# The table casts of an encoder layer: pieces cut into 256 rows, even rows first

## The chip, the cores and the metric

One Trainium2 chip, all 8 of its cores. Each core runs the same program on one of the 8 batch elements, 2048 tokens of 1024 numbers; nothing is exchanged between them. The metric is the device time of the slowest core in microseconds (us). A core has TensorE (matmul), VectorE (DVE), ScalarE (ACT), GpSimd (POOL), SyncE (SP) and 16 DMA engines.

## The reference

A layer with three parts. What matters here is the second, a product-key expert layer (PEER) with 16384 experts, whose two tables `u_tab` and `v_tab` have 16384 x 1024 numbers each:

```
h  = x + W_out [ RMSNorm(MLA(n)) || RMSNorm(DilatedSWA(n)) ],   n = RMSNorm(x)
h  = h + PEER(RMSNorm(h))
h  = h + sigmoid(RMSNorm(h) W_g) * (p W_p);  output RMSNorm(h)

PEER: per token and head the 16 best of 128 x 128 experts (eidx) and their softmax g
    a = gelu(einsum('td,thkd->thk', xc, u_tab[ec]))
    return einsum('thk,thkd->td', gc * a, v_tab[ec])
```

## The kernel before

The tokens are worked on in four blocks of 512 (`NB = 4`). The stages follow each other: input projections of all blocks (up to about 190 us), the dilated attention in 80 units (`DU`, to about 370 us), the latent attention in 256 units (to about 840 us) with the output projection of finished blocks and the expert choice ("route") of block 0 beside it, and then the expert layer.

The expert layer doesn't gather. It multiplies every token with all 16384 rows of u, applies the gelu, multiplies by a matrix of gates that is zero where an expert wasn't chosen, and multiplies by v. One pass over the tables serves one block of 512 tokens, so there are four passes. A pass has 128 ticks (`TICKS`). Tick n of the first product (`hstep`, L910) uses 128 experts of u, and tick m of the second (`ystep`, L925) half a piece of v. In the first pass the first 48 ticks of u run ahead (`AHEAD`), while block 3 is still finished; then u and v ticks alternate, v 17 ticks behind u. Beside each pass run the route of the next block and the last part (p) of the block before.

The tables come as float32, and TensorE takes bfloat16. POOL therefore issues 128 **casts**: DMAs from the float32 tables `u_d` and `v_d` in device memory to the bfloat16 copies `u16_d` and `v16_d`, also in device memory, 64 pieces of 256 rows x 1024 each for u and v. Piece c is read as 1 MB and written as 512 KB. The order is 8 of u, 8 of v, and so on (`CASTS`). Only DMAs issued by POOL convert types here. The function `cast` lets cast c go when cast c-2 has landed. Its calls in POOL's program follow other engines' progress: 8 casts during the projections, one per four units of the dilated attention (20), one per four units of the latent attention (64), and the rest one per three ticks of the second product. Between them POOL loads masks and weights and casts three groups of weights (`w16_d`, 2 MB written each).

SP's queue issues all loads of table pieces, in one written order (`ORDER`). `load_u(n)` brings 128 rows of u for tick n, three ticks ahead; `load_v(k)` brings a v piece for two ticks, three pieces ahead. In the first pass each waits until the cast of its piece has landed, and everything behind it in SP's queue waits too:

```
        def load_u(n):
            ...
            if n < TICKS:
                c = NCAST["u", n // 2]
                e.wait_ge(sig(f"cast{c % 8}", 16), c)
```

The later three passes read the finished copies. The matrix of gates (`gm`) is written to device memory by ACT's queue in packets of 512 bytes and read back by SP's.

Of the kernel before, what the change touches and what calls it, by code (L numbers as in the profile page):

```python
# [245 lines left out]
def build_pass(table, strict):  # L246
# [4 lines left out]
    def sig(name, step=1):  # L251
        if name not in sigs:
            sigs[name] = Sig(es.enter_context(nc.semaphore(name)), name, table, step)
        return sigs[name]

    def din(name, shape, dt=F32):
        return nc.dram_tensor(name, list(shape), dt, kind="ExternalInput").ap()

    def dint(name, shape, dt=BF16):
        return nc.dram_tensor(name, list(shape), dt, kind="Internal").ap()  # L260
# [11 lines left out]
    u_d = din("peer_u", [64, 256, 1024])  # L272
    v_d = din("peer_v", [64, 256, 1024])
# [10 lines left out]
    u16_d = dint("u16", [64, 256, 1024])  # L284
    v16_d = dint("v16", [64, 256, 1024])
# [305 lines left out]
    @block.gpsimd  # L591
    def _(h):
        e = Eng(h, strict)

        def load(name, key, out, in_):
            sig(name, 16).then_inc(h.dma_start(out=out, in_=in_), key)

        for g in range(6):
            h.dma_start(out=wcq[g].rearrange("p c m -> p (c m)"), in_=wfm_d[g]).then_inc(sig(f"wf{g // 3}", 16).sem, 16)
        load("wv", 0, wv_sb.rearrange("p c m -> p (c m)"), wv_d[:, :])  # L600
        h.dma_start(out=rotm, in_=rotm_d[:, :]).then_inc(sig("c_rot", 16).sem, 16)
        h.dma_start(out=ident, in_=ident_d[:, :]).then_inc(sig("c_rot", 16).sem, 16)
        for g in range(8):
            h.dma_start(out=wqk[g].rearrange("p c m -> p (c m)"), in_=wfm_d[6 + g]).then_inc(sig(f"wf{2 + g // 4}", 16).sem, 16)
        h.dma_start(out=iota2.rearrange("p i t -> p (i t)"), in_=iota2_d[:, :]).then_inc(sig("c_late", 16).sem, 16)
        h.dma_start(out=lkc.rearrange("p x a h -> p (x a h)"), in_=lkc_d[:, :]).then_inc(sig("c_late", 16).sem, 16)
        h.dma_start(out=keysT, in_=keys_d[:, :]).then_inc(sig("c_late", 16).sem, 16)
        h.dma_start(out=wk_sb.rearrange("p c m -> p (c m)"), in_=wk_d[:, :]).then_inc(sig("c_late", 16).sem, 16)
        h.dma_start(out=wv2_sb.rearrange("p c m -> p (c m)"), in_=wv2_d[:, :]).then_inc(sig("c_late", 16).sem, 16)
        casts = list(range(len(CASTS)))  # L610

        def cast(k):
            for _ in range(k):
                if casts:
                    c = casts.pop(0)
                    kind, n = CASTS[c]
                    if c >= 2:
                        e.wait_ge(sig(f"cast{(c - 2) % 8}", 16), c - 2)
                    load(f"cast{c % 8}", c, (u16_d if kind == "u" else v16_d)[n], (u_d if kind == "u" else v_d)[n])

        for b, gs_ in ((1, ("q1", "k1")), (2, ("cq1", "krs", "q1", "q3", "k1", "k3"))):
            for g in gs_:
                e.wait_ge(sig("pj"), (g, b))
                cast(1)
        e.wait_ge(sig("pj"), ("k3", 2))
        e.wait_ge(sig("pjv"), (15,))
        load("c_mask", 0, masks, masks_d[:, :])
        e.wait_ge(sig("qkT"), ("k3", 3))
        load("wuq", 0, wuq.rearrange("p c h m -> p (c h m)"), wuq_d[:, :])
        for n in range(len(DU)):  # L630
            if n in (9, 41):
                g = n // 32
                e.wait_ge(sig("DS"), n)
                load(f"w16{g}", 0, w16_d[8 * g:8 * g + 8], w3_d[8 * g:8 * g + 8])
            if n % 4 == 3:
                e.wait_ge(sig("DS"), n)
                cast(1)
        for n in range(256):
            if n == 30:
                e.wait_ge(sig("S"), n)  # L640
                load("w162", 0, w16_d[16:24], w3_d[16:24])
            if n % 4 == 0:
                e.wait_ge(sig("S"), n)
                cast(1)
        e.wait_ge(sig("pv"), 255)
        e.wait_ge(sig("xnm"), (3, 7))
        e.wait_ge(sig("h2s1", 16), 3)
        load("wpp", 0, wpp.rearrange("p j c m -> p (j c m)"), wpp_d[:, :])
        load("pt", 0, pT, pT_d[0])
        for m in range(TICKS):  # L650
            if m % 3 == 0 and casts:
                e.wait_ge(sig("Y"), m)
                cast(1)
        for b in range(1, NB):
            e.wait_ge(sig("pp"), (b - 1, 7))
            load("pt", b, pT, pT_d[b])
# [1111 lines left out]
```

## Time and profile before

| | us |
|---|---|
| median of 3 runs | 3297.25 |
| lowest and highest | 3293.54, 3298.15 |
| the profiled execution | 3299.79 |
| its span on the slowest core (2) | 3297.9 |
| spans of the other cores | 3267.2 to 3296.0 |

The span goes from a core's first to its last instruction. Engine shares are busy time over the span. In the DMA views, q0 is the queue of POOL, whose DMAs are called software_dynamic, q1 that of SP and q10 that of ACT; each has packets, MB written, and the time that its packets took as a share of the 16 DMA engines' time in the stretch. The time to landing of an issue goes from the issue on the engine's queue to the last byte. A name such as u<-peer_u is a cast (out<-in), s_all<-u a load of a table piece into on-chip memory.

### The profile page before, as it was taken

To read this page: it belongs to the slowest core of one execution; us is meant where nothing else is said; L and a number is where in the kernel's file an instruction comes from. 1 tells how busy PE (TensorE), PEld (TensorE's weight loads), DVE (VectorE), ACT (ScalarE), POOL (GpSimd) and SP (SyncE) were. 2 spreads that over 40 slices of the span, in tenths; PEclk is the share of its full clock that TensorE was granted. 3 is DMA by queue.
4 is the path that set the end of the run, shared out by engine and by line. 5 is a ranking of instruction groups with operands and counts; after the bars stand their busy time and mean duration, and the time that the engine had idled before them with its cause. 6 is when DMAs were issued, how large, how long until landed. Compare 5 with 4: busy or idle time off the path is not lost.

```text
span 3297.9 us, 51577 instructions; the slowest of 8 cores (3267.2 to 3297.9 us)
## 1 busy us (share of the span) xinstructions
PE 2707.1 (82%) x15720; PEld 1308.3 (40%) x16008; DVE 2028.2 (61%) x5366; ACT 1346.7 (41%) x2507; POOL 79.9 (2%) x164
## 2 busy tenths in 40 slices
PE   5877775767656778888998898899899889999996
PEld 2336332333323334444444444344444434444442
DVE  5546422868677588886488887448888742233334
ACT  4559884777635123334233334323343432221222
POOL 1000000000000000000000000000000000000000
PEclk9988898989888899999999999999999999999998
DMA  8379998897767789999656676475666646655652
GB/s 175 72 167 109 142 116 164 112 154 145 179 166 178 178 207 221 222 228 213 204 174 188 187 215 192 135 238 168 198 192 205 190 156 221 191 189 177 200 168 68
DMA packets 289961, 577.38 MB, mean 175 GB/s; under 512 B 20320, under 2 KB 157920, under 8 KB 276576
## 3 DMA queue, kind: packets, MB, share of 16 engines
q1 hardware_dynamic: 149088, 424.83, 42.8%
q0 software_dynamic: 8512, 82.13, 19.8%
q10 hardware_dynamic: 132096, 67.11, 7.9%
q8 instruction: 139, 2.28, 0.3%
q14 instruction: 126, 1.03, 0.1%
HBM read 564.88 MB, written 164.63 MB: 221 GB/s over the span
## 4 chain that ended last, share of the span: by engine, by line
PE 47%; DVE 26%; issue 9%; DMA 9%; ACT 7%; SPq 1%; DVEq 1%; ACTq 1%; another core or an unknown queue 0%
PE p_all L910 17%; DVE s_all L1237 17%; PE p_all L925 16%; ACT s_all L978 7%; DMA s_all<-u 3%; PE p_all L897 2%; PE p_all L939 2%; PE p_all L680 2%; DVE s_all L1240 2%; DMA s_all<-w 2%; PE p_all L871 1%; DVE s_all L1455 1%; DVE s_all L1451 1%; DVE s_all L1457 1%; PE p_all L821 1%
## 5 line engine op out<-in xcount | busy, mean ns | idle before, releaser
L978 ACT ACTIVATE s_all<-p_all 128x256 bf16<-128x256 f32 (+5 forms) x2196 | 1148.3, 577 | 1800.3 <-PE p_all L910 945.1
L1237 DVE TENSOR_TENSOR s_all<-s_all 128x1024 bf16<-128x1024 bf16 (+11 forms) x1436 | 1117.0, 795 | 515.0 <-ACT s_all L978 358.1
L910 PE MATMUL p_all<-s_all 128*128 128x512 bf16 x3985 | 990.8, 390 | 52.0 <-DMA s_all<-u 42.7
L925 PE MATMUL p_all<-s_all 128*128 128x512 bf16 x4005 | 972.3, 384 | 44.2 <-DVE s_all L1237 23.3
L925 PEld LDWEIGHTS p_all<-s_all 128*128 128x128 bf16 x4096 | 404.2, 99 | 540.3 <-issue 72.6
L910 PEld LDWEIGHTS p_all<-s_all 128*128 128x128 bf16 x4096 | 398.0, 100 | 507.2 <-issue 96.9
L1237 DVE TENSOR_TENSOR s_all<-s_all,p_all 128x512 f32<-128x512 f32 (+1 forms) x304 | 217.2, 714 | 455.3 <-PE p_all L925 391.5
L897 PE MATMUL p_all<-s_all 128*128 128x128 bf16 x2048 | 175.4, 226 | 171.9 <-DVE s_all L1237 133.0
L897 PEld LDWEIGHTS p_all<-s_all 128*128 128x128 bf16 x2048 | 139.8, 100 | 249.6 <-issue 213.4
L978 ACT ACTIVATE s_all<-s_all 128x512 f32<-128x512 f32 (+4 forms) x228 | 138.8, 620 | 140.0 <-DVE s_all L1237 117.2
L833 PE MATMUL p_all<-s_all 128*128 128x65 bf16 x2048 | 110.5, 199 | 67.8 <-ACT s_all L978 61.0
L821 PE MATMUL p_all<-s_all 128*128 128x512 bf16 x461 | 151.9, 404 | 6.2 <-issue 2.7
L833 PEld LDWEIGHTS p_all<-s_all 128*128 128x128 bf16 x2048 | 91.6, 101 | 161.1 <-issue 146.0
L1240 DVE SCALAR_TENSOR_TENSOR s_all<-s_all 128x512 bf16<-128x512 f32 (+2 forms) x164 | 113.7, 746 | 46.7 <-ACT s_all L978 46.0
L1237 DVE TENSOR_TENSOR s_all<-p_all,s_all 128x512 bf16<-128x512 f32 (+2 forms) x136 | 82.1, 625 | 77.2 <-PE p_all L810 51.5
L680 PE MATMUL p_all<-s_all 128*128 128x512 bf16 x439 | 106.7, 391 | 5.3 <-DVE s_all L1240 2.5
L871 PE MATMUL p_all<-s_all 128*128 128x512 bf16 x251 | 61.1, 401 | 33.2 <-DMA s_all<-w 31.9
L939 PE MATMUL p_all<-s_all 128*128 128x512 bf16 x251 | 63.6, 396 | 18.5 <-DVE s_all L1240 12.0
L680 PEld LDWEIGHTS p_all<-s_all 128*128 128x128 bf16 x448 | 44.6, 100 | 66.6 <-issue 17.5
L857 PE MATMUL p_all<-s_all 128*128 128x512 bf16 x249 | 59.3, 381 | 13.7 <-DMA s_all<-w 5.1
L1375 DVE RECIPROCAL s_all<-p_all 128x4 f32<-128x4 f32 x32 | 5.8, 182 | 102.1 <-PE p_all L833 100.3
L1455 DVE FIND_INDEX8 s_all<-s_all 128x8 uint32<-128x128 f32 x256 | 68.4, 285 | 0.1
(103 smaller groups left out, 1269.9 us busy)
## 6 DMA issues: line engine op xcount, KB each, us to landing
s_all<-u SPq DMA_DIRECT2D x512, 256.0 KB, 4.0
s_all<-v SPq DMA_DIRECT2D x256, 512.0 KB, 5.1
gm<-s_all ACTq DMA_DIRECT2D x64, 1024.0 KB, 7.0
s_all<-gm SPq DMA_DIRECT2D x64, 1024.0 KB, 6.6
u<-peer_u POOLq DMA_DIRECT2D x64, 512.0 KB, 8.9
v<-peer_v POOLq DMA_DIRECT2D x64, 512.0 KB, 10.2
s_all<-w SPq DMA_DIRECT2D x96, 256.0 KB, 3.4
s_all<-xb SPq DMA_DIRECT2D x16, 512.0 KB, 10.8
```

What stands on the lines that cost most here:

```text
L680: ins = h.matmul(pt, lhsT=wt[:, c, :], rhs=hnT[b % 2][:, c, :], start=c == 0, stop=c == 7)
L821: ins = h.matmul(sp[:, 512 * k:512 * k + 512], lhsT=KT[:, hd, 128 * kt:128 * kt + 128], rhs=qb_sb[n // 8 % 2], start=True, stop=True)
L833: ins = h.matmul(acc[:, q, 0:65], lhsT=Pr[n % 3][:, 512 * k + 128 * q:512 * k + 128 * q + 128], rhs=Vaug[:, kt, hd, :], start=kp == 0 and ...
L871: ins = h.matmul(pt, lhsT=wring[n % 4][:, c, :], rhs=src[:, c, :], start=c == 0, stop=c == 7)
L897: ins = h.matmul(pt[:, q, :], lhsT=oh[:, 1, tp, :, t], rhs=oh[:, 0, tp, :, t], start=True, stop=True)
L910: ins = h.matmul(pt, lhsT=Ub[n % 4][:, c, :], rhs=xn2[b % 2][:, c, :], start=c == 0, stop=c == 7)
L925: ins = h.matmul(pt, lhsT=Vb[k % 4][:, s, :], rhs=aslots(G * 16 + s)[:, 0, :], start=s == 0, stop=s == 15)
L939: ins = h.matmul(pt, lhsT=wring[n % 4][:, c, :], rhs=xpT[:, c, :], start=c == 0, stop=c == 7)
L978: return h.activation(out=out, in_=in_, func=func, **kw)
L1237: return h.tensor_tensor(out=out, in0=in0, in1=in1, op=op)
L1240: return h.scalar_tensor_tensor(out=out, in0=in0, scalar=gcols[:, g:g + 1], in1=in1, op0=ALU.mult, op1=ALU.mult)
L1455: ins = h.max_index(out=ix[:, 0:8], in_max=v[:, 0:8], in_values=s)
```

## The change

Both sides of a cast are seen as 2 x 128 x 1024: first the 128 even rows of the piece, then the 128 odd ones, each row being a run of 1024 numbers. Source and destination are permuted in the same way, so every row lands where it did. Nothing else is touched: number, order, size and waits of the casts stay, and so do the loads that read the copies.

```
--- before.py
+++ after.py
@@ -616,7 +616,8 @@
                     kind, n = CASTS[c]
                     if c >= 2:
                         e.wait_ge(sig(f"cast{(c - 2) % 8}", 16), c - 2)
-                    load(f"cast{c % 8}", c, (u16_d if kind == "u" else v16_d)[n], (u_d if kind == "u" else v_d)[n])
+                    load(f"cast{c % 8}", c, (u16_d if kind == "u" else v16_d)[n].rearrange("(a b) n -> b a n", b=2),
+                         (u_d if kind == "u" else v_d)[n].rearrange("(a b) n -> b a n", b=2))
```

On POOL, from the last weight load of the start to the first casts of v (w<-w is a cast of weights), the difference between the two programs is this; a form is the shape in which the DMA is handed over:

```order
 L608 DMA s_all<-wk 128x1024
 L609 DMA s_all<-wv 128x1024
-L596 DMA u<-peer_u 16x16384 x8
+L596 DMA u<-peer_u 2x128x1024 x8
 L596 DMA s_all<-masks 128x3328
 L596 DMA s_all<-wuq 128x3072
-L596 DMA v<-peer_v 16x16384 x2
+L596 DMA v<-peer_v 2x128x1024 x2
 L596 DMA w<-w 64x16384
```

No instruction moved; the form of each cast changed, and it is the same for all 128. On the other engines only the line numbers behind the added line grew by one.

## Rows read from the trace of the kernel before

**Rows 1.** the page: engines, busy us (share) xinstructions; chain that ended last, by engine.
```profile
PE 2707.1 (82%) x15720; PEld 1308.3 (40%) x16008; DVE 2028.2 (61%) x5366; ACT 1346.7 (41%) x2507; POOL 79.9 (2%) x164
...
PE 47%; DVE 26%; issue 9%; DMA 9%; ACT 7%; SPq 1%; DVEq 1%; ACTq 1%; another core or an unknown queue 0%
```

**Rows 2.** POOL by stretches: start:end, length, busy (xissues), PEclk, DMA share, GB/s.
```profile
100.00:220.00 120.00, 5.01 (x10) 0.92 0.61 129
220.00:370.00 150.00, 11.06 (x22) 0.83 0.93 114
370.00:840.00 470.00, 31.63 (x65) 0.89 0.90 141
1080.00:1562.00 482.00, 17.53 (x36) 0.93 0.89 212
```

**Rows 3.** timeline of POOL: start us, busy us, issue [idle before <-releaser].
```profile
340.58 0.49 POOL L596 DMA_DIRECT2D u<-peer_u  x1 [4.29 <-DMA u<-peer_u]
345.17 0.49 POOL L596 DMA_DIRECT2D u<-peer_u  x1 [4.11 <-DMA u<-peer_u]
```

**Rows 4.** timeline of SP's queue, the first table loads.
```profile
824.89 1.27 SPq L430 DMA_DIRECT2D s_all<-u  x3
```

**Rows 5.** DMA view, 840:1080: packets, MB, share; issues, KB, us to landing.
```profile
q1 hardware_dynamic: 10004, 27.96, 40.7%
q10 hardware_dynamic: 24696, 12.55, 20.6%
...
s_all<-u SPq DMA_DIRECT2D x47, 256.0 KB, 4.2
```

**Rows 6.** DMA view, 1080 to 1580 us, loads of u.
```profile
s_all<-u SPq DMA_DIRECT2D x82, 256.0 KB, 7.3
```

**Rows 7.** DMA view, 16 to 26 us, the software queue.
```profile
q0 software_dynamic: 422, 0.81, 48.0%
```

**Rows 8.** DMA view, 100 to 200 us, the software queue and the first casts.
```profile
q0 software_dynamic: 345, 4.79, 36.2%
...
u<-peer_u POOLq DMA_DIRECT2D x8, 512.0 KB, 6.9
```

**Rows 9.** DMA view, 236 to 370 us.
```profile
q0 software_dynamic: 720, 13.63, 92.1%
q1 hardware_dynamic: 538, 0.99, 2.9%
```

**Rows 10.** timeline of DVE, where it multiplies by the masks.
```profile
236.24 0.66 DVE L1237 TENSOR_TENSOR s_all<-s_all 128x960 bf16<-128x960 bf16 x1 [14.22 <-ACT s_all L978]
```

**Rows 11.** DMA view, 370 to 560 us, the queue of SP.
```profile
q1 hardware_dynamic: 2774, 9.49, 18.7%
```

**Rows 12.** DMA view, 560 to 840 us, the queues of SP and ACT.
```profile
q1 hardware_dynamic: 3820, 16.35, 25.4%
q10 hardware_dynamic: 8328, 4.23, 7.3%
```

**Rows 13.** DMA view, 1580 to 2000 us: no casts.
```profile
q1 hardware_dynamic: 24192, 67.91, 53.4%
q10 hardware_dynamic: 22704, 11.54, 10.6%
...
s_all<-u SPq DMA_DIRECT2D x97, 256.0 KB, 3.7
```

**Rows 14.** L925 alone, 840:1645: length, PE busy (x), PEld busy (x), PEclk, DMA, GB/s.
```profile
840.00:1645.00 805.00, 245.50 (x981) 100.03 (x1005) 0.90 0.80 200
```

**Rows 15.** waits over the span: engine, line <- releaser: us, times, longest us.
```profile
PE p_all L910 <- DMA s_all<-u: 42.7, 9, 15.6
```

**Rows 16.** the page: software queue (packets, MB, share); cast issues (us to landing).
```profile
q0 software_dynamic: 8512, 82.13, 19.8%
...
u<-peer_u POOLq DMA_DIRECT2D x64, 512.0 KB, 8.9
v<-peer_v POOLq DMA_DIRECT2D x64, 512.0 KB, 10.2
```

## The prediction

> **What bounds the kernel now.** I read the page's engine shares and chain first, then stretches of the span, then the POOL and DMA queues. TensorE is busy 82% of the span and carries 47% of the chain that ends last [rows 1]. The reader is to see in the queues that the table casts are a side job, done just early enough. POOL issues 8 casts before 220 us, 20 in 220 to 370, 64 in 370 to 840 and the last 36 in 1080 to 1562 [rows 2] (the first three rows count 10, 22 and 65 issues, since the masks, wuq and three w casts are among them). Where POOL runs flat out its casts come about 4.5 us apart, and each start is released by the landing of a cast [rows 3]: the code lets cast c go only when cast c-2 has landed. If one takes T from issue to landing, two are in flight and the pace is one per T/2. Who needs them: the load of the first table piece starts at 824.9 us [rows 4]. From 840 to 1080 the loads of 47 ticks are issued [rows 5], from 1080 to 1580 another 82 [rows 6]; with the first three that is 132, so the first pass over the tables takes its 128 ticks there. Each tick needs one more cast (a u piece every two ticks, a v piece every two), so after 1080 us one is wanted every 6.1 us (500 / 82).
>
> **What the change does.** It adds no instruction, wait or byte. Before, a cast's form was 16 stretches of 16384 elements, as the order of POOL's queue prints it; now it is 2 x 128 x 1024. Two things follow. A piece becomes 256 packets of 2048 written bytes in place of 16 of 32 KB. And the outermost count is 2 and no longer 16. How the 16 DMA engines are dealt out no row of the trace tells, as every transfer in it has an outermost count of 16 or more. I take it that the outermost count decides, so that a cast lies on two engines, 128 rows on each, and that the next cast takes the next two.
> The Trainium skill, "DMA: Bandwidth & Descriptors", section "Why a DMA increments its semaphore by 16 and not by 1", says that a transfer is spread over the largest number of engines up to 16 that divides the slowest dimension of both sides, and that for fewer than 16 a software-issued one takes consecutive engines from a cursor that moves on; by it the sum below stands. No run here shows it yet.
>
> **The price of a cast.** The trace has software packets of this very size, 2048 bytes written from 4096 read: the weight loads at the start. In 16 to 26 us the software queue moved 422 packets in 48.0% of 16 engines [rows 7]: 0.480 x 160 / 422 = 0.18 us. So 128 rows keep one engine for 23.0 us. Beside the data a landing has some 2.5 us: the first eight casts land in 6.9 us, and the data takes about 4 of it (36.2% x 1600 us / 4.79 MB x 0.524 MB = 63 engine-us a cast, 4.0 us on 16) [rows 8]. The other end is the price under full load: in 236 to 370 us the software queue used 92.1% x 16 x 134 = 1975 engine-us for 13.63 MB [rows 9], 76 per cast, or 38 us on two engines. I take 23.0, the row of the same packet size: four engines at their own pace draw a quarter of what sixteen do, so they should not meet the limit that the full stretch shows.
> The other queues need the same engines. With a share u of an engine's time taken by them, T = 23.0 / (1 - u) + 2.5.
>
> **The sum.** Casts 0 to 7 are 4 to 18 us apart by their gates and are done about 220 us. The masks queue behind them on four engines and may land some 20 us later, but DVE stands idle for 14.2 us up to 236 us anyway [rows 10], so I cost that at nothing (5 us if that cover is gone). From there the casts set their own pace:
> 220 to 370 us: u = 0.03 [rows 9], T = 26.2, pace 13.1; I take off 15 us for the first w cast (2 MB on all 16 engines). 135 / 13.1 = 10.3 casts.
> 370 to 560: u = 0.19 [rows 11], T = 30.9, pace 15.4; with the second w cast (190 - 15) / 15.4 = 11.3.
> 560 to 840: u = 0.33 [rows 12], T = 36.8, pace 18.4; with the third (280 - 15) / 18.4 = 14.4. So 44 casts are done at 840 us, where before there were 92. The work up to there is not late, since the casts have no reader in it.
> 840 to 1080: u = 0.61 [rows 5], which gives a pace of 31; without any disturbance it is 12.8. I take 22, the middle, since a cast's packets and a load's can at most take turns: 10.9 casts, 54.9 in all at 1080 us. Tick 50 is due then, so this still suffices, barely.
> After 1080 the ticks want a cast every 6.1 us and get one every T/2, so they wait: SP's load waits for the cast, the matmuls for the load. The loads thin out with them. A tick takes 2.77 us on each engine (64.0% of 420 us for 97 ticks, in the stretch without casts [rows 13]), and two ticks pass in one T: T = 23.0 + 5.5 + 2.5 = 31.0, pace 15.5. The 73.1 casts that are left take 1133 us, and the last lands at 2213 us.
> The last v piece is read by ticks 126 and 127 of the second product. In the kernel before, 1005 of its weight loads, some 126 x 8, are over at 1645 us [rows 14], which leaves 3297.9 - 1645 = 1653 us. These need no cast and stay: later passes read the finished bf16 tables, and their side work has a fixed order. With 5 us for the last load the span is 2213 + 5 + 1653 = 3871 us. The profiled run took 3299.8 us, 1.9 more than its span and 2.5 over the median of 3297.25; I forecast **3870 us**, 17% slower.
> What large packets cost others goes away at the same time (loads of u land in 7.3 us beside casts and in 3.7 without [rows 6, 13]), but while the casts are the bound this is hidden.
>
> **Rivals.**
> 1. Same mechanism, other price. If the other queues cost the casts nothing, T = 25.5 and the pace 12.8: 220 + 45 + 120 x 12.8 = 1801, and 1801 + 5 + 1653 + 2 = 3461 us. If each cast pays 38 us beside the same tick loads, T is 46, pace 23: 265 + 120 x 23 = 3025, 4685 us. The row of the same packet size is nearer, so I see 3450 to 4300 as this case's own range.
> 2. All casts on the same two engines. Two in flight then help nothing; the pace is 23.0 / (1 - u), so 24, 28 and 34 us in the first stretches, 27.6 casts at 840 us, and about 25.8 (23.0 + 2.77) from then on: 840 + 100.4 x 25.8 = 3430, and 1660 more: 5090 us.
> 3. Not slower: the rows are dealt over all 16 engines, 16 each. A cast then takes 16 x 0.18 = 2.9 us of each engine, less than now. The pace stays with the gates and with memory, and the loads no longer wait behind 32 KB packets. The price of that waiting is bounded by TensorE's idle time ended by u loads, 42.7 us in the whole span [rows 15], which it is unlikely to give back in full: 0 to 40 us gained, or 5 lost if 256 rows are slower to write out; I take 3285. It decides when the engines are dealt by rows or bytes and not by the outermost count.
>
> **How the numbers follow.** Two engines in turn: 0.68, nine parts of it in ten within 3450 to 4300. One fixed pair: 0.10. All sixteen: 0.16, of which 0.09 faster by over 0.2%, 0.05 within it and 0.02 slower. The remaining 0.06 are other ways of being slower (four or eight engines, packets made late). A range of 3255 to 4300 leaves out the fixed pair and the ends, about 2 in 10. Of differences under about 0.2% a measurement of this kernel can tell nothing. Slower by more: 0.86.
>
> **What the profile would show.** The software queue has 39232 packets in place of 8512 (128 x 240 more) and the same 82.13 MB: this holds in each case [rows 16]. The landing of u<-peer_u and v<-peer_v, now 8.9 and 10.2 us [rows 16], is 26 to 37 us if two engines carry a cast and the next two the next, near 50 if it is always the same two, and under 10 if it is sixteen. POOL's idle time goes from matmuls to the casts' own landings. The last cast is issued near 2180 us, not before 1562. TensorE is as busy as before up to 1080 us, under half from there to 2210, and as before after it; its granted clock may fall in the thin part, which costs nothing there. A landing of 30 us with an unchanged time would make the step wrong that says who waits; landings under 10 us the step on the two engines.

## The result and the profile after

The changed kernel takes 3840.55 us, the median of 6 runs, against 3296.78 for the kernel before in the same runs; the ratio is 1.1616, 95% interval 1.1585 to 1.1646. Forecast were 3870 us. In some executions of any kernel here one die, sometimes both, runs at a lower clock and the time is some per cent longer; two of the changed kernel's 6 were such, and the ratios and all times of single runs given here, as its 3813 to 3847 us in the others, leave them out. The profiled execution took 3813.43 us with a span of 3811.6.

The page of the changed kernel, for [rows 1] and [rows 16]: engines, DMA queues (packets, MB, share of 16 engines), the chain by engine and its first lines, and the issues with their time to landing:

```profile
PE 2769.2 (73%) x16008; PEld 1316.2 (35%) x16008; DVE 2029.3 (53%) x5366; ACT 1346.4 (35%) x2507; POOL 154.4 (4%) x164
...
q1 hardware_dynamic: 149088, 424.83, 36.1%
q0 software_dynamic: 268608, 83.04, 15.7%
...
DMA 43%; PE 32%; DVE 13%; issue 6%; ACT 4%; SPq 1%; another core or an unknown queue 1%; DVEq 0%; ACTq 0%; POOLq 0%; POOL 0%
DMA u<-peer_u 21%; DMA v<-peer_v 19%; PE p_all L926 12%; PE p_all L911 12%; DVE s_all L1238 9%; ACT s_all L979 4%; PE p_all L681 2%; PE p_all L940 2%; DVE s_all L1241 1%; DMA s_all<-u 1%; PE p_all L898 1%; SPq L462 1%; PE p_all L822 1%; PE p_all L872 1%; DMA s_all<-vd 1%
...
u<-peer_u POOLq DMA_DIRECT2D x64, 512.0 KB, 32.1
v<-peer_v POOLq DMA_DIRECT2D x64, 512.0 KB, 27.9
```

The casts, absent from the chain before, are now 40% of it. They land in 28 to 32 us in place of 9 to 10. TensorE does the same work (2769 us busy, 2707 before, where 288 of its matmuls are missing from the trace) and waits more. Note what a share does not tell: the software queue uses a smaller part of the 16 engines than before (15.7% against 19.8%) and yet sets the end, since few engines at a time carry each cast (how many, the experiments ask).

POOL's timeline of the changed kernel in the first pass, for [rows 3], with the last three casts:

```profile
1429.01 1.06 POOL L596 DMA_DIRECT2D u<-peer_u  x1 [10.49 <-DMA v<-peer_v]
1441.81 1.06 POOL L596 DMA_DIRECT2D u<-peer_u  x1 [11.74 <-DMA u<-peer_u]
...
2081.61 2.12 POOL L596 DMA_DIRECT2D v<-peer_v  x2 [30.56 <-DMA v<-peer_v]
2115.83 1.06 POOL L596 DMA_DIRECT2D v<-peer_v  x1 [32.10 <-DMA v<-peer_v]
```

The casts wait for landings of casts (x2 is a pair issued back to back), and the last goes at 2116 us and no longer at 1561. The waits of the changed kernel (us in total, times, longest) show who pays, with [rows 15] to compare:

```profile
POOL u L596 <- DMA u<-peer_u: 668.8, 43, 32.6
...
PE p_all L911 <- DMA s_all<-u: 460.2, 38, 92.4
```

TensorE's idle time before the first product, ended by u loads, went from 42.7 to 460.2 us; the span grew by 513.7. By stretches (length, then busy us and instructions of each engine, granted clock, DMA share, GB/s) it is the first pass that is stretched:

```profile
840.00:1080.00 240.00, 136.35 (x754) 65.96 (x754) 148.91 (x423) 97.85 (x232) 12.86 (x13) 0.80 0.72 162
1080.00:2150.00 1070.00, 524.38 (x2548) 235.55 (x2548) 426.48 (x1298) 178.50 (x441) 73.06 (x70) 0.76 0.56 131
2150.00:2600.00 450.00, 408.43 (x2222) 196.53 (x2222) 358.49 (x1018) 167.36 (x403) 0.00 (x0) 0.96 0.65 191
```

From 1080 to 2150 us TensorE is busy 49% of the time, at a mean granted clock of 0.76, a mixture of its levels of 1.2 and 2.4 GHz, while it stands still again and again between ticks; after the last cast it is back at 91% and 0.96.

### The profile page after: what moved, and what is told of

Its sections match the earlier page's. It is cut to its first block, busy times and chain, and to the rows that moved or that the text cites. A ratio compares the mean times of both kernels' runs of the same rounds, so it can differ in the third digit from the quotient of the medians.

```text
span 3811.6 us, 51865 instructions; the slowest of 8 cores (3765.6 to 3811.6 us)
## 1 busy us (share of the span) xinstructions
PE 2769.2 (73%) x16008; PEld 1316.2 (35%) x16008; DVE 2029.3 (53%) x5366; ACT 1346.4 (35%) x2507; POOL 154.4 (4%) x164
## 3 DMA queue, kind: packets, MB, share of 16 engines
q0 software_dynamic: 268608, 83.04, 15.7%
## 4 chain that ended last, share of the span: by engine, by line
DMA 43%; PE 32%; DVE 13%; issue 6%; ACT 4%; SPq 1%; another core or an unknown queue 1%; DVEq 0%; ACTq 0%; POOLq 0%; POOL 0%
DMA u<-peer_u 21%; DMA v<-peer_v 19%; PE p_all L926 12%; PE p_all L911 12%; DVE s_all L1238 9%; ACT s_all L979 4%; PE p_all L681 2%; PE p_all L940 2%; DVE s_all L1241 1%; DMA s_all<-u 1%; PE p_all L898 1%; SPq L462 1%; PE p_all L822 1%; PE p_all L872 1%; DMA s_all<-vd 1%
## 5 line engine op out<-in xcount | busy, mean ns | idle before, releaser
L911 PE MATMUL p_all<-s_all 128*128 128x512 bf16 x4096 | 1041.8, 401 | 461.1 <-DMA s_all<-u 460.2
L926 PE MATMUL p_all<-s_all 128*128 128x512 bf16 x4096 | 983.1, 385 | 46.8 <-DVE s_all L1238 46.8
L911 PEld LDWEIGHTS p_all<-s_all 128*128 128x128 bf16 x4096 | 404.1, 102 | 950.6 <-issue 558.1
L1238 DVE TENSOR_TENSOR s_all<-s_all,p_all 128x512 f32<-128x512 f32 (+1 forms) x304 | 217.3, 715 | 839.9 <-PE p_all L926 771.1
L926 PEld LDWEIGHTS p_all<-s_all 128*128 128x128 bf16 x4096 | 405.8, 99 | 556.4 <-issue 95.2
L898 PEld LDWEIGHTS p_all<-s_all 128*128 128x128 bf16 x2048 | 141.4, 101 | 278.6 <-issue 240.5
L822 PE MATMUL p_all<-s_all 128*128 128x512 bf16 x512 | 160.8, 398 | 1.5 <-DVE s_all L1238 1.5
L834 PEld LDWEIGHTS p_all<-s_all 128*128 128x128 bf16 x2048 | 90.5, 100 | 144.6 <-issue 130.2
L681 PE MATMUL p_all<-s_all 128*128 128x512 bf16 x448 | 109.2, 395 | 5.6 <-DMA s_all<-wfm 2.6
L596 POOL DMA_DIRECT2D u<-peer_u x64 | 68.5, 1070 | 1045.3 <-DMA u<-peer_u 668.8
L596 POOL DMA_DIRECT2D v<-peer_v x64 | 67.9, 1061 | 908.0 <-DMA v<-peer_v 536.5
L872 PE MATMUL p_all<-s_all 128*128 128x512 bf16 x256 | 63.0, 407 | 36.1 <-DMA s_all<-w 35.2
L940 PE MATMUL p_all<-s_all 128*128 128x512 bf16 x256 | 63.7, 394 | 18.3 <-DVE s_all L1241 12.0
L858 PE MATMUL p_all<-s_all 128*128 128x512 bf16 x256 | 64.6, 400 | 16.2 <-DMA s_all<-w 10.0
```

Source lines behind the costliest of these rows:

```text
L681: ins = h.matmul(pt, lhsT=wt[:, c, :], rhs=hnT[b % 2][:, c, :], start=c == 0, stop=c == 7)
L822: ins = h.matmul(sp[:, 512 * k:512 * k + 512], lhsT=KT[:, hd, 128 * kt:128 * kt + 128], rhs=qb_sb[n // 8 % 2], start=True, stop=True)
L834: ins = h.matmul(acc[:, q, 0:65], lhsT=Pr[n % 3][:, 512 * k + 128 * q:512 * k + 128 * q + 128], rhs=Vaug[:, kt, hd, :], start=kp == 0 and ...
L872: ins = h.matmul(pt, lhsT=wring[n % 4][:, c, :], rhs=src[:, c, :], start=c == 0, stop=c == 7)
L898: ins = h.matmul(pt[:, q, :], lhsT=oh[:, 1, tp, :, t], rhs=oh[:, 0, tp, :, t], start=True, stop=True)
L911: ins = h.matmul(pt, lhsT=Ub[n % 4][:, c, :], rhs=xn2[b % 2][:, c, :], start=c == 0, stop=c == 7)
```

## The experiments

Each is the kernel before or the changed one with the edit shown, in shortened form: `dst, src = ....` stands for both sides of the cast, and waits are put in words. The first four ask what makes a cast slow.

**Outermost count 16, rows of 2 KB all the same** (twice):

```
-  dst, src = ....rearrange("(a b) n -> b a n", b=2)
+  dst, src = ....rearrange("(a b) n -> b a n", b=16)
```

> Each cast still as 256 rows of 2 KB in a shuffled order, but with 16 as the outermost count (16 x 16 x 1024). Theory (the outermost count sets the number of DMA engines, the rest is the pace that follows): a cast lies on 16 engines again, lands in under 10 us, and the time is 3285 (3260 to 3305). Rival (rows of 2 KB or the jumps between them are what costs): the landing stays near 28 us and the time near 3840.

> The kernel of the first experiment again (16 x 16 x 1024), for its small gain. Theory (loads no longer wait behind packets of 32 KB, all else is equal): a ratio of 0.992 to 0.998 to the kernel before. Rival (the 0.996 was scatter): 0.999 to 1.001.

Measured: 3264.58 to 3287.05 us, ratio 0.996 (0.9927 to 0.9993), and again 3275.42 to 3280.14 us, ratio 0.9945 (0.9927 to 0.9964). The issues of the first run on its page:

```profile
q0 software_dynamic: 39232, 82.13, 19.7%
...
u<-peer_u POOLq DMA_DIRECT2D x64, 512.0 KB, 9.7
v<-peer_v POOLq DMA_DIRECT2D x64, 512.0 KB, 9.5
```

The rows and the jumps between them cost nothing: 256 packets a cast, landing as before, and a slightly faster kernel. The rival fell. How far the small packets explain the gain isn't shown: TensorE's waits for u and w loads sink only from 42.7 and 31.9 us to 36.8 and 24.2, and loads of u in 1080 to 1580 us land in 6.9 and 7.6 us in the two profiles, before in 7.3.

**Outermost count 2 with the large packets of before** (2 x 8 x 16384):

```
-  dst, src = ....rearrange("(a b) n -> b a n", b=2)
+  dst, src = ....rearrange("(a b m) n -> b a (m n)", b=2, m=16)
```

> Outermost count 2, but with the 32 KB runs of the kernel before (2 x 8 x 16384). Theory: two engines, 8 large packets each; 8 x 2.4 to 3 us, so a landing of 22 to 30 us and a time of 3700 to 3900. Rival (the small rows cost): under 11 us and 3300.

Measured: 3660.38 us, in one run. From its page, the landings of the casts and the chain that ended last; then its waits, and its DMA view of 1080 to 1580 us:

```profile
u<-peer_u POOLq DMA_DIRECT2D x64, 512.0 KB, 24.8
v<-peer_v POOLq DMA_DIRECT2D x64, 512.0 KB, 24.2
...
DMA s_all<-u 16%; PE p_all L911 16%; PE p_all L926 15%; DVE s_all L1238 11%; ACT s_all L979 5%; DMA s_all<-w 4%; DMA gm<-s_all 2%; PE p_all L681 2%; DMA s_all<-v 2%; PE p_all L940 2%; DVE s_all L1241 1%; PE p_all L898 1%; PE p_all L872 1%; PE p_all L858 1%; PE p_all L822 1%
```

```profile
PE p_all L911 <- DMA s_all<-u: 262.7, 39, 22.6
```

```profile
s_all<-v SPq DMA_DIRECT2D x32, 512.0 KB, 21.2
s_all<-u SPq DMA_DIRECT2D x49, 256.0 KB, 20.5
```

A landing of 24.5 us without one row of 2 KB: the outermost count is the cause of the landing. The time is another matter. It lies 40 us below the expected span, and it was not made in the expected way: no cast is in the chain between 840 and 1950 us, loads of u are. From about 1590 us on POOL waits for its gates and no longer for landings, so the casts are in time there, and their last goes at 1904 us. What costs in this kernel is that a u load lands in 20.5 us beside such casts, where it takes 7.5 beside the rows of the changed kernel (1080 to 2200 us), and the ticks wait for the loads themselves. An estimate of why: the casts used 22.2% of 16 engines for 38 casts in 500 us, which is 2.9 us for each 32 KB packet; a load has 8 packets on each engine, and taking turns with such packets would make up to 23 us. That loads and casts take turns packet by packet is not shown otherwise.

So the same count of 2 costs by two paths, in the changed kernel by late casts and here by late loads. This run shows what makes a cast slow; it doesn't show how slow casts cost the changed kernel its time.

**Four in flight** (the changed kernel otherwise):

```
-  if c >= 2: wait for cast c - 2
+  if c >= 4: wait for cast c - 4
```

> The changed kernel with cast c waiting for cast c-4 in place of c-2. Theory (each cast takes the next two engines, a cast's own length is the limit): four casts run side by side on 8 engines, each still lands in 26 to 38 us, the pace is T/4 = 7 to 9 us, and the time falls to 3300 to 3400. Rival (all casts share one pair of engines, or one making of packets): the landing doubles to 55 or more, the time stays at 3800 to 3850.

Measured: 3349.54 and 3360.46 us, ratio 1.0204 (1.0167 to 1.0242), landing on its page:

```profile
u<-peer_u POOLq DMA_DIRECT2D x64, 512.0 KB, 31.9
v<-peer_v POOLq DMA_DIRECT2D x64, 512.0 KB, 34.7
```

Twice as many casts side by side land about as fast as before (32 and 28 us), where a shared pair of engines, or one maker of packets for all, would have doubled it. Some seven eighths of the loss are gone without touching a cast's form. Of the 2% left it is only known that waits for stores go with them: ACT waits 102.3 us for the gate matrix's stores, in the kernel before 24.1.

**Outermost counts 8 and 4** (b=8 and b=4 in the same place):

> Outermost count 8 (8 x 32 x 1024). Theory: 8 engines, 32 rows each, 32 x 0.18 = 5.8 us and 2.5 beside it: a landing of 8 to 10 us, a pace of 4 to 5 us, so no waits of the ticks: 3290 (3265 to 3310). Rival (rows cost): near 3840 as with 2.

> Outermost count 4 (4 x 64 x 1024). Theory: 4 engines, 64 rows each: 64 x 0.18 = 11.5 us and some 3 beside it, so a landing of 14 to 20 us and a pace of 7 to 10 us. That is close to the gates' own 7.3 us up to 840 us and faster than their 13.4 us after 1080, so the ticks hardly wait: 3290 (3270 to 3330). Rival (the time follows the landing in proportion, half of the loss left at half of the landing): 3297 + 270 = 3570.

Measured: 3280.69 us for 8, in one run (the kernel before took 3280 to 3297 us in the same series), with a landing above the expected 8 to 10 us; and 3304.69 to 3322.92 us for 4, ratio 1.0051 (1.0019 to 1.0082), with a landing inside the expected span. First 8, then 4:

```profile
u<-peer_u POOLq DMA_DIRECT2D x64, 512.0 KB, 12.4
v<-peer_v POOLq DMA_DIRECT2D x64, 512.0 KB, 11.6
```

```profile
u<-peer_u POOLq DMA_DIRECT2D x64, 512.0 KB, 18.9
v<-peer_v POOLq DMA_DIRECT2D x64, 512.0 KB, 18.5
```

The landing goes 10, 12, 19, 30 us for 16, 8, 4 and 2. With 16, 32, 64 and 128 rows on an engine at 0.18 us each, this leaves about 7 us beside the rows each time, an estimate. The loss goes none, none, 0.5%, 16%. So the time doesn't follow the landing in proportion: with 4 the pace (half the landing) is already past the 6.1 us that the ticks want, and the lead of the casts makes nearly all of it good; with 2 it doesn't.

The other experiments ask where in the program a slow cast costs.

**Only the last 36 casts slow** (`if c >= 92:` before the view with b=2):

> Only casts 92 to 127, those of the first pass of the ticks, in the changed form. Theory: they are issued from 1080 us on, no longer every 13.4 us by their gates but every 15.5 to 18.5 us (the pace of the changed kernel after and before 1080 us), so the last lands at 1640 to 1750 us where the last v piece is wanted at 1615: 3320 to 3430, about 3380. Rival (each slow cast costs 4.2 us): 3450; rival (slow casts cost by the bandwidth that they take from the loads, which is the same here as before): 3297.

Measured: 3422.31 to 3427.93 us, ratio 1.0393 (1.0361 to 1.0424), inside the expected span though 45 us over its middle, and 25 us below the rival with a fixed price per slow cast. By the time alone this run doesn't tell the two apart; the kernel with four in flight does, where 128 casts as slow cost some 70 us in all. The last of them goes at 1722.44 us: 36 casts in 642 us, 18 us apart, the slow end of what was expected. This is 130 us for 36 casts, all in the first pass.

**Only the first 40 casts slow** (`if c < 40:`):

> Only casts 0 to 39 in the changed form (2 x 128 x 1024), the other 88 as before. Theory (the casts have no reader before 825 us, so what counts is only whether a piece is ready for its tick): cast 39 goes near 710 us as in the changed kernel, the 52 behind it then follow every 4.5 us and are done near 950 us, ahead of tick 50 at 1080 us; the time is that of the kernel before, 3297 (3280 to 3325, the upper end for a dilated attention that starts 24 us late as in the changed kernel). Rival (each slow cast costs something wherever it runs, 543 us / 128 = 4.2 us each): 3297 + 170 = 3467.

Measured: 3409.47 and 3419.41 us. Both expectations missed: 118 us lost (the kernel before takes 3296 us in these runs), though the first of those pieces is read only from 818 us on. The DMA view of 840 to 1080 us of this kernel, for [rows 5]:

```profile
q0 software_dynamic: 1232, 19.93, 71.4%
...
s_all<-u SPq DMA_DIRECT2D x25, 256.0 KB, 19.3
gm<-s_all ACTq DMA_DIRECT2D x5, 1024.0 KB, 69.6
```

The 52 fast casts that had piled up run one after the other from 743 us on and fill the engines (their share is 1.00) just when the first ticks and the gate matrix's stores start; in the kernel before 47 u loads are issued in this stretch, landing in 4.2 us, and here 25, in 19.3 us. Two runs separate the parts.

**The pile-up alone, no slow cast**: the kernel before with one wait more.

```
+  if c == 40: wait for unit 204 of the latent attention
```

> The kernel before, all casts in its own form, with one wait added: cast 40 (and so all behind it) goes only at unit 204 of the latent attention, near 743 us, where cast 40 went in the kernel whose first 40 casts were slow and which took 3409 to 3419 us instead of about 3297. Theory A (what costs there is the catching up: 52 large casts back to back from 743 to 1080 us beside the gate matrix's stores and the first loads): the same loss without any slow cast, 3380 to 3420. Theory B (the slow casts themselves cost, by the late start of the dilated attention and by slowed loads before 743 us): 3295 to 3320.

Measured: 3385.92 and 3387.66 us, ratio 1.0273 (1.0243 to 1.0302). In 840 to 1080 us:

```profile
q0 software_dynamic: 1297, 17.07, 61.1%
...
s_all<-u SPq DMA_DIRECT2D x29, 256.0 KB, 16.2
...
gm<-s_all ACTq DMA_DIRECT2D x5, 1024.0 KB, 48.6
```

Theory A holds: 91 of the 118 us are lost here too, without any slow cast. (Unit 204 was reached earlier than thought, so cast 40 went at 709 and not at 743 us.) The profiles say where the rest lies. On the slowest core the first u load goes at 824.9 us in the kernel before, at 818.2 with the 40 slow casts and at 797.4 here, and on all eight cores here between 786 and 799 against 816 to 826 before. From that load to the end of the span it is 2473 us before and 2589 us in both others. So the pile-up costs 116 us either way. The held casts leave the engines free before it (the software queue used 1% of them from 460 to 700 us, before 61%), and the work up to the first load is done some 27 us sooner; the slow casts gain only 7 us there.

**The pile-up with small packets** (b=2 below cast 40, b=16 from there on):

> Casts 0 to 39 as in the changed kernel, the other 88 as 16 x 16 x 1024 in place of 16 runs of 32 KB. If the loss of the kernel with 40 slow casts (3409 to 3419) comes from large packets before which the stores and loads of 840 to 1080 us wait: 3300 to 3350, most of the 115 us gone. If it comes from the memory traffic of 52 casts in a row, whatever their packets: 3380 to 3410.

Measured: 3383.82 and 3411.25 us, ratio 1.0305 (1.0257 to 1.0353); stores of the gate matrix land in 55.5 us in the same stretch. Small packets help little if at all, the two runs being 27 us apart: most of it is the traffic itself (the DMA share there is 1.02), not the size of a packet.

**The changed kernel with its first 8 casts in the old form** (`if c >= 8:`):

> The changed kernel with casts 0 to 7 in the form of before, so that the masks (landed at 248 us in place of 203) and the reloads of vd are not slowed. The dilated attention then starts at 233 us and no longer at 257. If the chain of casts alone sets the end: the ninth cast goes at 220 in place of 252 us, and the time falls by about 30 us, from 3840 to 3810 (3790 to 3825). If the late start had cost nothing: 3840.

Measured: 3782.47 us, in one run. That is 31 to 65 us below the single runs of the changed kernel and 8 below the expected 3790 to 3825, so the size was missed: the gain is larger. Profile against profile it is 31: a span of 3780.6 against 3811.6. Cast 8 goes at 222.31 us, 29.4 earlier, and the last at 2085.08, 30.8 earlier. So the chain of casts passes a delay on in full; how much more than 31 us the time gains is open with one run. The first u load, too, goes earlier, at 777 to 795 us on the eight cores against 811 to 828 in the changed kernel.

**Rows for every cast, weights too** (16 x 16 x 1024 and 16 x 64 x 1024):

```
-  load(f"w16{g}", 0, w16_d[8 * g:8 * g + 8], w3_d[8 * g:8 * g + 8])
+  load(f"w16{g}", 0, rows(w16_d[8 * g:8 * g + 8]), rows(w3_d[8 * g:8 * g + 8]))
```

> The better form (16 x 16 x 1024, ratio 0.9945 to the kernel before) for the table casts, and the same for the three casts of weights (16 x 64 x 1024 in place of 64 x 16384), whose 32 KB packets the loads still meet. If packet size is what the loads gain from: 0.990 to 0.995; if those three are too few to matter: 0.994 to 0.996, the same as without them.

Measured: ratio 0.9918 (0.9898 to 0.9938), 3267.61 to 3276.26 us. This beats both kernels. Whether the weights' part adds anything is open, as this interval overlaps with that of the 0.9945 (0.9927 to 0.9964) without it.

## Why the prediction was right, and where its parts were off

**Two engines a cast, other engines for the next: shown by the landings.** The landing of 28 to 32 us, the dose of 16, 8, 4 and 2, the slow landing with large packets too, and the unchanged landing with four in flight all say so. No view shows single engines, so that it is the very next two is not seen. This is the rule of the Trainium skill that stood beside the step ("DMA: Bandwidth & Descriptors", "Why a DMA increments its semaphore by 16 and not by 1"), and the runs agree with it for casts from device memory to device memory.

**The pace in the ticks: right.** Forecast 15.5 us a cast after 1080 us. Measured: from the issue at 1079.84 us to that at 2115.83 us there are 67 casts, 15.5 us each. The total is right, its parts are less sure: the queues of SP and ACT used 24.9% and 6.5% of the engines' time from 1080 to 2120 us, which is 9.7 of every 31 us and not the 5.5 of the sum. With that the sum would give 35 us for a cast, and 28 to 33 were measured, so its terms don't simply add.

**The pace before them: off, in both directions.** The forecast had 44 casts done at 840 us and 54.9 at 1080. POOL had issued 48 and 61 by then, and two of these were in flight:

```profile
220.00:840.00 620.00, 44.63 (x43) 0.89 0.55 109
840.00:1080.00 240.00, 12.86 (x13) 0.80 0.72 162
```

(43 issues with three of weights: 40 casts after the first 8, then 13.) The term that failed is the division by 1 - u, which takes the other queues' share of time for a share lost. It gave 36.8 us for 560 to 840 us and measured are 27.0 (v) and 30.8 (u), with the other queues at 30%; v casts take 25.0 us in 236 to 370 us, with SP's queue at 3.7%, where the formula gives 26.4. So the base of 23.0 us holds, and the rest grows by some 4 us where the formula adds 10. In 840 to 1080 us the pace is 240 / 13 = 18.5 and not 22. That is some 4 casts in hand at 1080, 4 x 15.5 = 62 us. The last cast went at 2116 us and its piece was fetched at 2148, where 2213 was forecast for its landing: 65 us early.

**The masks "at nothing": wrong, 31 us.** POOL and DVE in the kernel before, where masks, first use and cast 8 follow each other:

```profile
192.19 0.56 POOL L596 DMA_DIRECT2D s_all<-masks  x1 [20.61 <-PE p_all L700]
220.63 0.50 POOL L596 DMA_DIRECT2D v<-peer_v  x1 [6.47 <-PE p_all L726]
...
217.34 1.43 DVE L1237 TENSOR_TENSOR s_all<-s_all 128x1024 bf16<-128x1024 bf16 x2 [1.97 <-ACT s_all L978]
```

and in the changed kernel:

```profile
204.57 0.59 POOL L596 DMA_DIRECT2D s_all<-masks  x1
251.66 1.09 POOL L596 DMA_DIRECT2D v<-peer_v  x1 [36.49 <-PE p_all L727]
...
248.14 1.76 DVE L1238 TENSOR_TENSOR s_all<-s_all 128x1024 bf16<-128x1024 bf16 x3 [32.37 <-DMA s_all<-masks]
```

The step misread [rows 10]. The idle time of 14.2 us up to 236 us lies behind the first products with the masks, which come at 217.3 us, so nothing covered a late landing. Nor was it 20 us late: the masks went 12.4 us later, as POOL had first to issue cast 7, itself 32 us late (casts 0 to 7 were done at about 243 us and not at 220), and landed after 43.4 us in place of 11.0. With the first 8 casts in the old form they land after 10.2. That is 45 us in all, and cast 8, whose gate lies behind the first masked products, went at 251.66 and not at 220.63 us. TensorE then waits 7 us more, to 257.7 us, for the reload of vd; before it goes on at 233.2. There it is the issuing on SP's queue that became slow (one of its issues before and after), and not the landing of 22.0 and 23.2 us; why isn't shown:

```profile
208.31 2.81 SPq L462
```

```profile
225.69 8.58 SPq L462
234.31 23.23 DMA s_all<-vd
```

The price of 5 us that the step names for a lost cover was too small. The run with the first 8 casts in the old form gave 31 us of span back.

**The tail: right.** 3811.6 - 2148 = 1664 us behind the last v piece's load, forecast 1658.

**The sum** lies within 1% of the median (3870 against 3840.55), and 57 us over the profiled run. So near a hit is partly luck, as two errors work against each other: the casts were cheaper before 1080 us (65 + 31, about 95 us) and started later (31 us). What was right by its own steps is the mechanism, the total pace in the ticks and the tail.

**The packets: forecast 39232 "in each case", measured 268608.** With 16 as the count the 39232 appear to the packet. With 2 there are 128 x 1792 more, of 4 bytes each (83.04 - 82.13 = 0.91 MB), 14 x 128 a cast: as many for each of the 14 engines without data as there are rows on each of the two that carry it. 8 as the count gives the same sum, 39232 + 128 x 8 x 32 = 72000:

```profile
q0 software_dynamic: 72000, 82.26, 18.0%
```

**"The work up to there is not late, since the casts have no reader in it": right in the sum, by luck.** In the changed kernel the first u load goes at 825.6 us, before at 824.9. But two effects cancel there. The dilated attention starts 24 us late, and the thinner stream of casts lets the other work go faster: with the first 8 casts in the old form, and so without the late start, the first u load goes at 777 to 795 us on the eight cores, where it is 816 to 826 in the kernel before. The casts have no reader up to there and still take time from its work. And the runs with 40 slow or held casts show that a lead built too late is paid for when it is caught up.

## What to carry to other kernels

When the view of a DMA like these casts is changed, look at its outermost count before its packet size: counts of 8, 4 and 2 made it land as if on so many DMA engines, and neither the program's order nor the mean load of the engines gives it away. A side job with a lead costs little while the lead lasts (0.5% with a count of 4); once its pace keeps its readers waiting, its whole chain shows in the time. First aid here was more of it in flight, the cure a count of 16. And a side job that is held back and then runs at full speed has a price of its own (2.7% here), if it catches up just when the main work begins its own loads. Look at the chain, too, before taking a time for a proof: the kernel with large packets came out 40 us from its expected span, and by another path.

## What was not expected of the hardware

- By the packet counts, a software-issued cast on two engines puts one packet of 4 bytes on each other engine for every row on one of its own. In 1080 to 2120 us the software queue used 25.2% of 16 engines for 68 casts, 61.7 engine-us each; 256 rows at 0.18 us are 46, which leaves 15.6 us for 1792 small packets, an estimate of 9 ns each.
- POOL takes 1.06 us to issue such a cast and 0.49 for one of 16 runs of 32 KB. It is not the rows alone: the same 256 rows take 0.56 us with a count of 16, 0.66 with 8 and 0.84 with 4, as the number of small packets grows.
- A cast of 256 rows of 2 KB over 16 engines is hardly slower than one of 16 runs of 32 KB: 9.7 and 9.5 us to landing against 8.9 and 10.2 over the whole kernel, and beside the ticks of 1080 to 1580 us 12.6 and 10.7 against 8.5 and 10.0.
